# The busiest expert is taken once, behind the loop, with 192 slots

## The edit

The expert with the most tokens is found on the chip. It is left out of the loop for its first 192 tokens, and is taken once, in code of its own behind the loop. The first 128 slots (0 to 127) go as before. For slots 128 to 191 a second chain runs on the same split weights: the stationary operand of its matmuls holds the high parts of the 64 rows in columns 0 to 63 and their low parts in columns 64 to 127, and is multiplied by `w_hi` and by `w_lo`, so that a block has 8 more matmuls of 128x512. The two halves are added where the hidden rows are turned (with a stacked identity, `twice`) and at the end. If the busiest expert has more than 192 tokens, the rest of them stays as one job in the loop. The loop has then 7 jobs, plus one for each further batch of an expert; the two additions to the output behind it follow one another. The output has 128 more spare rows, which unfilled added slots are scattered to. The core of the diff (semaphores, buffers and the waits of the plain first-slot parts are left out):

```diff
+    MORE = P // 2
+    MIN_JOBS, MAX_JOBS = EXPERTS - 1, EXPERTS - 1 + 2 * SEQ // (P + 1)
+    TABLE = MAX_JOBS + 2
...
-    SPARE, N_OUT = P, 3
+    SPARE, N_OUT = 2 * P, 4
...
         @block.sync
...
+            e = sp.value_load(job_table[0:1, 0, bass.ds(jobs, 1)], min_val=0, max_val=EXPERTS - 1)
+            for b in range(RAW, EB):
+                sp.wait_ge(lo_ready, jobs * EB + (b - RAW + 1))
+                expert_block(e, b)
...
         @block.gpsimd
...
+            for n in range(2):
+                pool.dma_start(out[SEQ + n * P:SEQ + (n + 1) * P, :], xrow[:, :]).then_inc(s_out, 16)
...
+            pool.wait_ge(slots_c, 3)
+            pool.indirect_dma_start(xrow_c[:, :], None, xs_rows[:, :], bass.IndirectOffsetOnAxis(slot_from_c[:, 0:1], 0)).then_inc(s_gather_c, 16)
...
+            pool.wait_ge(y_taken, jobs * 2 + 4)
             pool.wait_ge(s_out, jobs * 16 + 16 * N_OUT)
-            pool.wait_ge(held_step, jobs * 2 + 1)
+            hold_for(jobs * 2 + 1)
+            pool.indirect_dma_start(out[:, :], bass.IndirectOffsetOnAxis(slot_now[:, 0:1], 0), ytok[:, :], None,
+                                    compute_op=ALU.add).then_inc(s_out, 16)
+            pool.wait_ge(y_taken_c, 2)
+            pool.wait_ge(s_out, jobs * 16 + 16 * N_OUT)
+            hold_for(jobs * 2 + 2)
+            pool.indirect_dma_start(out[:, :], bass.IndirectOffsetOnAxis(slot_to_c[:, 0:1], 0), xrow_c[:, :], None,
+                                    compute_op=ALU.add).then_inc(s_out, 16)
+            pool.wait_ge(s_out, jobs * 16 + 16 * (N_OUT + 2))
+            pool.wait_ge(held_step, jobs * 2 + 3)
...
         @block.tensor
...
+            pe.wait_ge(sel_c, 3)
+            for j in range(2):
+                mm = nc.tensor.matmul(psum[1][:, 0:4], psel_c[:, j, :, :], ids[:, j, 0:4], start=(j == 0), stop=(j == 1))
+            mm.then_inc(ids_c, 1)
...
+            def more_matmuls(bank, terms, w_h, w_l, first, last):
+
+                n, total = 0, 2 * len(terms)
+                for w in (w_h, w_l):
+                    for x, k, c in terms:
+                        mm = nc.tensor.matmul(bank[:, :], x, w[:, k, c:c + BANK], start=(first and n == 0), stop=(last and n == total - 1))
+                        n += 1
+                return mm
+
+            def product_last(kind, i, bank, bank_c):
+
+                for h in range(2):
+                    b = epos[kind, i, h]
+                    pe.wait_ge(lo_ready, jobs * EB + (b + 1))
+                    parts = weight_rows(w_hi, b), weight_rows(w_lo, b)
+                    ks = range(4 * h, 4 * h + 4)
+                    split_matmuls(bank, [(xg_hi[:, k * P:(k + 1) * P], xg_lo[:, k * P:(k + 1) * P], k - 4 * h, 0) for k in ks],
+                                  *parts, h == 0, h == 1)
+                    if b == 0:
+                        pe.wait_ge(ready_c, 1)
+                    more_matmuls(bank_c, [(xg_c[:, k, :], k - 4 * h, 0) for k in ks], *parts, h == 0, h == 1).then_inc(split_used, 1)
+
+            def turn_last(i):
+
+                pe.wait_ge(hid_done, jobs * FB + (i + 1))
+                for f in range(4):
+                    tr = nc.tensor.transpose(psum[0][:, f * P:(f + 1) * P], ehid[:, f * P:(f + 1) * P], ident[:, :])
+                tr.then_inc(turn_done, 1)
+                pe.wait_ge(gate_taken_c, i + 1)
+                pe.wait_ge(up_taken_c, i + 1)
+                for n, t in enumerate((gate_c, up_c)):
+                    for f in range(4):
+                        c = (4 * n + f) * MORE
+                        mm = nc.tensor.matmul(psum[1][:, c:c + MORE], t[:, f * P:(f + 1) * P], twice[:, :], start=True, stop=True)
+                mm.then_inc(hid_turned_c, 1)
+
+            def down_last(i, h):
+
+                if h == 0:
+                    pe.wait_ge(turn_ready, jobs * FB + (i + 1))
+                    pe.wait_ge(act_ready_c, i + 1)
+                    if i == 0:
+                        pe.wait_ge(y_taken, jobs * 2 + 2)
+                b = epos["d", i, h]
+                pe.wait_ge(lo_ready, jobs * EB + (b + 1))
+                parts = weight_rows(w_hi, b), weight_rows(w_lo, b)
+                first, last = i == 0 and h == 0, i == FB - 1 and h == 1
+                for half in range(2):
+                    mm = split_matmuls(psum[6 + half], [(act_hi[:, i % 2, f * P:(f + 1) * P], act_lo[:, i % 2, f * P:(f + 1) * P], f - 2 * h, half * BANK)
+                                                        for f in range(2 * h, 2 * h + 2)], *parts, first, last)
+                if last:
+                    mm.then_inc(down_done, 1)
+                for half in range(2):
+                    mm = more_matmuls(psum[4 + half], [(act_c[:, i % 2, f, :], f - 2 * h, half * BANK) for f in range(2 * h, 2 * h + 2)],
+                                      *parts, first, last)
+                mm.then_inc(split_used, 1)
+
+            pe.wait_ge(s_gather_c, 16)
+            for k in range(KD):
+                tr = nc.tensor.transpose(psum[3][:, k * MORE:(k + 1) * MORE], xrow_c[0:MORE, k * P:(k + 1) * P], ident[0:MORE, 0:MORE])
+            tr.then_inc(turned_c, 1)
+            pe.wait_ge(x_ready, jobs * 2 + 2)
+            for i in range(FB):
+                if i > 0:
+                    pe.wait_ge(turn_ready, jobs * FB + i)
+                    pe.wait_ge(hid_done_c, i)
+                product_last("g", i, psum[0], psum[1])
+                product_last("u", i, psum[2], psum[3])
+                if i > 0:
+                    down_last(i - 1, 0)
+                turn_last(i)
+                if i > 0:
+                    down_last(i - 1, 1)
+            for h in range(2):
+                down_last(FB - 1, h)
...
         @block.scalar
...
+            act_e.wait_ge(turned_c, 1)
+            a_(xg_c[:, :, 0:MORE], psum[3][:, :].rearrange("p (k t) -> p k t", t=MORE), ACT.Copy).then_inc(high_c, 1)
+            for i in range(FB):
+                end = epos["g", i, 1]
+                high_parts_last(end + 2)
+                wait_split_used(act_e, jobs, end)
+                a_(esilu[:, i % 2, :], psum[0][:, :], ACT.Silu).then_inc(silu_done, 1)
+                a_(gate_c[:, :], psum[1][:, :], ACT.Copy).then_inc(gate_taken_c, 1)
+                high_parts_last(min(epos["u", i, 1] + 3, EB - 1))
+                act_e.wait_ge(turn_done, jobs * FB + (i + 1))
+                a_(act_hi[:, i % 2, :], psum[0][:, :], ACT.Copy).then_inc(turn_high, 1)
+                act_e.wait_ge(hid_turned_c, i + 1)
+                a_(silu_c[:, :, :], psum[1][:, 0:4 * MORE].rearrange("p (f t) -> p f t", t=MORE), ACT.Silu).then_inc(silu_done_c, 1)
+                act_e.wait_ge(hid_done_c, i + 1)
+                a_(act_c[:, i % 2, :, 0:MORE], hid_c[:, :, :], ACT.Copy).then_inc(act_high_c, 1)
+            high_parts_last(EB - 1)
+            act_e.wait_ge(s_out, jobs * 16 + 16 * N_OUT)
+            act_e.wait_ge(slots_ready, jobs * 5 + 5)
+            act_e.wait_ge(down_done, 1)
+            for half in range(2):
+                a_(ytok[:, half * BANK:(half + 1) * BANK], psum[6 + half][:, :], ACT.Copy, scale=gate_now[:, 0:1]).then_inc(y_taken, 1)
+            wait_split_used(act_e, jobs, EB - 1)
+            for half in range(2):
+                a_(y_c[0:MORE, half, :], psum[4 + half][MORE:P, :], ACT.Copy, scale=slot_sums_c[MORE:P, 3:4]).then_inc(y_half_c, 1)
...
         @block.vector
...
+            steps.did(v.max(most[:, :], counts[:, 1, :]))
+            steps.did(v.tensor_scalar(counts[:, 2, :], counts[:, 0, :], float(P), 1.0, ALU.is_gt, ALU.add))
+            steps.settle()
+            steps.did(v.max_index(most_at[:, :], most[:, :], counts[:, 1, :]))
+            steps.did(v.scalar_tensor_tensor(counts[:, 3, :], counts[:, 0, :], float(P + MORE), counts[:, 2, :], ALU.is_gt, ALU.subtract))
+            steps.settle()
+            steps.did(v.tensor_copy(busiest[:, :], most_at[:, :]))
+            steps.settle()
+            steps.did(v.scalar_tensor_tensor(counts[:, 3, :], iota_f[:, 0:EXPERTS], busiest[:, 0:1], counts[:, 3, :], ALU.is_equal, ALU.mult))
+            steps.did(v.tensor_scalar(past_end[:, :], busiest[:, 0:1], -float(EXPERTS), None, ALU.add))
+            steps.settle()
+            steps.did(v.tensor_tensor(cum[:, 0, EXPERTS:], counts[:, 2, :], counts[:, 3, :], ALU.add))
...
+            jobs = dve.value_load(n_jobs[0:1, 0:1], min_val=MIN_JOBS, max_val=MAX_JOBS)
+            e = dve.value_load(job_table[0:1, 0, bass.ds(jobs, 1)], min_val=0, max_val=EXPERTS - 1)
+            more = iota_f[:, P:P + MORE].unsqueeze(1).broadcast_to([P, 2, MORE])
+            for j in range(2):
+                v.tensor_scalar(psel_c[:, j, :, :], more, pos[:, j, bass.ds(e, 1)], mask[:, j, bass.ds(e, 1)],
+                                ALU.is_equal, ALU.mult).then_inc(sel_c, 1)
+            v.tensor_copy(ids[:, :, 3:4], comb[:, :, bass.ds(e, 1)]).then_inc(sel_c, 1)
...
+            dve.wait_ge(high_c, 1)
```

(176 more changed lines are left out.)

## What the kernel has to compute

```python
def moe_swiglu(h, w_router, b_router, w_e_gate, w_e_up, w_e_down):
    B, L, D = h.shape                                  # 1, 272, 1024; only the 256 tokens are needed
    hf = h.reshape(B * L, D)
    logits = (hf @ w_router).astype(jnp.float32) + b_router.astype(jnp.float32)
    top_v, top_i = lax.top_k(logits, TOP_K)            # 2 of 8
    gates = jax.nn.softmax(top_v, axis=-1)
    combine = jnp.sum(jax.nn.one_hot(top_i, N_EXPERTS, dtype=jnp.float32) * gates[..., None], axis=1)
    out = jnp.zeros((B * L, D), jnp.float32)
    for e in range(N_EXPERTS):
        y = swiglu(hf, w_e_gate[e], w_e_up[e], w_e_down[e])   # (silu(x wg) * (x wu)) wd, 1024 -> 3584 -> 1024
        out = out + combine[:, e:e + 1] * y.astype(jnp.float32)
    return out.astype(h.dtype).reshape(B, L, D)
```

## The kernel as it stood

| | before |
|---|---|
| time, median of 3 runs | 1839.99 us (1839.53 to 1840.37) |
| time of the profiled execution | 1838.9 us |
| its span in the trace | 1837.0 us |
| TensorE matmul busy | 1759.6 us (96%), 9882 instructions |
| VectorE busy | 1403.8 us (76%) |
| ScalarE busy | 1130.7 us (62%) |
| GpSimd busy | 326.4 us (18%) |
| HBM read | 505.34 MB, mean 279 GB/s over the span |

### Profiler output for the unedited kernel

How to read it: one execution, slowest core, us unless ns; L and a number is a source line. 1 busy time by engine, 2 the same in 40 slices (tenths; PEclk the granted TensorE clock), 3 DMA queues, 4 the chain that set the end, 5 groups by cost and what they waited for, 6 DMA issues and landing times.

```text
span 1837.0 us, 26247 instructions
## 1 busy us (share of the span) xinstructions
PE 1759.6 (96%) x9882; PEld 1532.0 (83%) x9882; DVE 1403.8 (76%) x1400; ACT 1130.7 (62%) x995; POOL 326.4 (18%) x130
## 2 busy tenths in 40 slices
PE   7899989999898988999999999999999999999997
PEld 6888889999897888788888888888888888888885
DVE  7984553550499555888888888888888888888887
ACT  4344544344334453777777777777777777777775
POOL 0133325777112430010010100100001001010010
PEclk9999999999999998999999999999999999999998
DMA  6442344555454346899999999999999999999994
GB/s 222 152 138 92 115 138 138 165 170 171 153 161 134 98 136 231 309 384 360 398 369 367 382 381 376 379 351 388 386 373 388 362 379 376 366 386 382 375 384 178
DMA packets 144253, 514.12 MB, mean 280 GB/s; under 512 B 8208, under 2 KB 81984, under 8 KB 95424
## 3 DMA queue, kind: packets, MB, share of 16 engines
q1 hardware_dynamic: 140208, 498.80, 72.3%
q0 software_dynamic: 3984, 14.45, 2.8%
HBM read 505.34 MB, written 7.88 MB: 279 GB/s over the span
## 4 chain that ended last, share of the span: by engine, by line
PE 65%; DVE 3%; ACT 1%; issue 1%; DMA 0%; ACTq 0%; POOL 0%; POOLq 0%; DVEq 0%
PE bank L1009 57%; PE bank L762 4%; PE bank L1054 1%; DVE bank L1460 1%; PE bank L1064 0%; ACT w_hi L1108 0%; DVE w_lo L1329 0%; PE bank L1027 0%; DMA out_y<-ytok,slot_now 0%; PE bank L872 0%; ACT gates L1220 0%; PE bank L895 0%; PE bank L896 0%; DVE gates L1557 0%; PE bank L1016 0%
## 5 line engine op out<-in xcount | busy, mean ns | idle before, releaser
L1675 DVE TENSOR_TENSOR w_lo<-raw,w_hi 128x2048 fp32r<-128x2048 f32 x381 | 867.3, 2290 | 117.9 <-ACT w_hi L1275 117.6
L1275 ACT ACTIVATE w_hi<-raw 128x2048 fp32r<-128x2048 f32 x378 | 727.9, 1926 | 212.6 <-PE bank L1009 212.6
L1009 PE MATMUL bank<-w_hi,xg_hi 128*128 128x512 f32 x1008 | 399.8, 397 | 1.2 <-DVE xg_lo L1682 1.2
L1009 PE MATMUL bank<-w_hi,xg_lo 128*128 128x512 f32 x1008 | 394.2, 391 | 0.0
L762 PE MATMUL bank<-hn_hi,w_hi 128*128 128x272 f32 (+1 forms) x1152 | 346.3, 301 | 20.4 <-DVE hn_lo L1353 8.6
L762 PE MATMUL bank<-hn_hi,w_lo 128*128 128x272 f32 (+1 forms) x1152 | 336.7, 292 | 0.0
L762 PE MATMUL bank<-hn_lo,w_hi 128*128 128x272 f32 (+1 forms) x1152 | 336.0, 292 | 0.0
L690 POOL TENSOR_TENSOR w_lo<-raw,w_hi 128x2048 fp32r<-128x2048 f32 (+1 forms) x53 | 240.9, 4563 | 261.4 <-ACT w_hi L1108 261.4
L1009 PE MATMUL bank<-w_lo,xg_hi 128*128 128x512 f32 x1008 | 272.0, 392 | 0.0
L762 PEld LDWEIGHTS bank<-hn_hi,w_hi 128*128 128x128 f32 x1152 | 222.6, 193 | 28.5 <-issue 19.4
L1108 ACT ACTIVATE w_hi<-raw 128x2048 fp32r<-128x2048 f32 (+1 forms) x92 | 173.4, 1888 | 90.0 <-PE bank L762 53.1
(11 more groups left out here) (268 smaller groups left out, 1764.3 us busy)
## 6 DMA issues: line engine op xcount, KB each, us to landing
raw<-in_w_e SPq DMA_DIRECT2D x381, 1024.0 KB, 7.1
raw<-in_w_in SPq DMA_DIRECT2D x42, 1024.0 KB, 5.0
raw<-in_w_ff_gate SPq DMA_DIRECT2D x11, 1024.0 KB, 5.3
raw<-in_w_ff_up SPq DMA_DIRECT2D x11, 1024.0 KB, 5.2
raw<-in_w_ff_down SPq DMA_DIRECT2D x10, 1024.0 KB, 5.0
raw<-in_w_out SPq DMA_DIRECT2D x8, 1024.0 KB, 4.8
raw<-in_w_attn_o SPq DMA_DIRECT2D x4, 1024.0 KB, 4.9
fbm<-f_rows POOLq DMA_DIRECT2D x2, 1088.0 KB, 6.5
```

Source lines behind the costliest of these rows:

```text
L1009: mm = nc.tensor.matmul(bank[:, :], lhs, w[:, k, c:c + BANK], start=(first and n == 0), stop=(last and n == total - 1))
L1275: a_(w_hi[:, b % SPLIT, :], raw[:, b % RAW, :], ACT.Copy).then_inc(hi_ready, 1)
L1675: v.tensor_tensor(w_lo[:, b % SPLIT, :], raw[:, b % RAW, :], w_hi[:, b % SPLIT, :].bitcast(F32), ALU.subtract).then_inc(lo_ready, 1)
```

## Timing with the edit

The kernel needs nearly the same time, 0.14% less.

The change gained almost nothing: 1836.66 us (median of 20 runs, 1834.09 to 1840.48) after 1839.15 us (20 runs, 1836.93 to 1843.59), a ratio of 0.9986 (95% interval 0.998 to 0.9993). The two profiled spans are all but equal, 1837.0 us before and 1836.9 us after.

What follows compares the result with a forecast made beforehand. TensorE was taken to bound the loop and the heavy job. Terms: -240 (two jobs) + 202 (heavy job) + 7 (waits) + 4 (routing) + 5 (end) = -22 us, from 1840 to about 1818 us, range 1811 to 1831.

Steps and rivals of the forecast that it cites:

- One expert is taken twice; two jobs of the loop go, one heavy one comes: Expert loop: two jobs removed, 239.8 us; one job with 20 matmuls per block for 12 added, about 202 us.
- The case of over 192 tokens: Busiest expert exceeds 192 tokens: loop keeps 8 jobs, heavy one only adds, about 1938 us; chance one in ten.
- TensorE bounds the loop: Expert loop: TensorE busy in all 119.9 us of a job at full clock; DMA not waited for, VectorE and ScalarE have slack.
- 229 ns a matmul, in the loop as before and in the last job: Expert matmuls: 72 take 16.51 us, 229 ns each; the heavy job's 42 x 20 therefore take 192.4 us.
- The 56 added turning matmuls take half of one with 128 columns, 0.11 us each, 6 us: Heavy last job: 56 added small turning matmuls moving 64 columns, priced at half of 6.36/32, 6 us.
- Waits of 7 us in the last job: Heavy last job: about 4 us uncovered in its first step, about 3 us for the change from loop to tail.
- 4 us more before the loop: Routing before the loop: some twenty more small VectorE operations and register loads while TensorE waits, estimated 4 us.
- 5 us more at the end: After the last matmul: second scatter of 6.0 us with its issue, behind the first, less 1.8 us overlapped matmuls.

## Afterwards

### Why the prediction was wrong

The forecast was 1818 us, 22 us less; it came to 1836.66 us, 2.5 us less. **The main cause: the change's new small buffers pushed the stationary operands of the expert matmuls (`xg_hi`, `xg_lo`, `act_hi`, `act_lo`) from byte 182592 to 183520 of the partition, and there every matmul of 128x512 takes 234.2 ns instead of 229.2.** With the kernel before left as it was, and only these four operands (with small routing tables behind them, which the loop doesn't read) put at 183520, its matmuls took 234.2 ns too and the kernel 1862.4 us instead of 1839.0. With the changed kernel left as it was and only they put at another address, 190848, its matmuls took 227.1 ns and the kernel 1812.4 us. The loop has 7 x 504 = 3528 such matmuls and the last job 840, of which 336 use added operands that took 234 ns too, at an address of their own. 5.0 ns each are 17.6 + 4.2 = 22 us, about what the change should have given.

Step by step:

- **One expert is taken twice; two jobs of the loop go, one heavy one comes: right.** Weight blocks split fell from 381 to 336, which is 8 jobs. The case of over 192 tokens, held at one in ten, didn't come.
- **TensorE bounds the loop: right.** It is busy in all 120 of 120 us at full clock, before and after, and so nothing hid the 5 ns.
- **229 ns a matmul, in the loop as before and in the last job: the step that failed.** The price was taken over from the old layout as if it belonged to the instruction. It belonged to the instruction and its operand's address, and the sum left the addresses out. The runs showed 234.2 ns at the new address, and 227.1 to 234.2 ns with nothing but the address changed. It cost 17.6 us in the loop, which the sum had left unchanged, and 4.2 us in the last job.
- **The 56 added turning matmuls take half of one with 128 columns, 0.11 us each, 6 us: mis-sized.** They took 1.73 us per step, 0.22 us each, 12.1 us in all. The trace records each of these fp32 matmuls of the code twice: 8 in a step are 16 records, and the 32 records of 6.36 us before the loop, from which the price was taken, are 16 matmuls of 0.40 us. The 56 were counted in the code and the price by record. The halving was no better founded, though by luck it came near: half of 0.40 is 0.20 us, but those 6.36 us ran at a mean granted clock of 0.58. The rows of the same gather after the change, its own matmuls alone, show 10 records in 2.0 us at 0.50 and 11 in 1.0 us at 1.00, so at full clock one of the code with 128 columns takes about 0.2 us (an estimate from these rows), as much as one with 64. Halving for the columns made up for the clock. (Half of 6.36/32 is also 0.10 and not 0.11 us.) Before, all engines; then after, only the gather's matmuls:

```profile
736.60:742.90 6.30, 6.30 (x34) 6.30 (x35) 4.12 (x11) 3.02 (x3) 0.19 (x1) 0.58 0.42 170
```

```profile
737.80:739.80 2.00, 2.00 (x10) 2.00 (x11) 0.50 0.87 348
...
741.00:742.00 1.00, 1.00 (x11) 1.00 (x10) 1.00 0.06 21
```

- **Waits of 7 us in the last job: right in sum, in part by luck.** The turn of the added rows took 0.6 us, the wait for their split 1.3 us, and in step 0 the waits on VectorE's `ehid` (0.9 us) and `hid_c` (1.9 us) stand uncovered, as forecast: 4.7 us. The 12 matmuls behind them took 4.33 us for 2.81, at a mean granted clock of 0.67, between the two levels of 1.2 and 2.4 GHz; in the 3 us before, TensorE had been busy for 1.28 us. That 1.5 us wasn't forecast, and makes 6.2 us in all. It isn't the same each time: with all the overlaid buffers 32 bytes later, the same 12 took 3.04 us at 1.00, and with the four operands at 190848 they took 5.49 us at 0.50.
- **4 us more before the loop: right in size, but mostly by luck.** The loop begins 2.4 us later (746.88 for 744.43 us). Only 1.3 us of it are the routing's: from the start of its matmuls to that of the loop it is 13.76 us for 12.44, with VectorE reading two register values (1.85 us idle) ahead of the last rows' split. The other 1.1 us arose before that, and is scatter: in the five profiled executions of the old program, the buffers moved or not, those matmuls start anywhere from 731.3 to 736.0 us, and in that of the change at 733.1. TensorE had been busy for 3.90 of the 6.8 us before the loop, and its clock stood at 0.55 from 747.7 to 751.3 us, where it was 1.00 before. The first 72 matmuls took 18.66 us, 1.8 more than later ones; before it was 16.75, 0.25 more. That is another 1.5 us, which wasn't forecast.
- **5 us more at the end: wrong in sign.** It is 11.8 us behind the last matmul for 13.5. The forecast let the second scatter wait for the first to land; by the code it waits only for those before, and it was issued 2.5 us behind the first. And it overlooked that the old loop's last pass split three blocks for nobody, one of them in ScalarE's queue ahead of the result (1.9 us).

The misses add up: 17.6 + 4.2 + 6.1 (turns) - 6.7 (end) - 0.8 (waits) - 0.1 (start) = 20.3 us, of the 22 us between the forecast gain and that of the spans; the rest isn't accounted for. The misses at the turns and at the end nearly cancel, which is luck.

### What to carry to other kernels

An edit that allocates anything ahead of hot buffers also moves them, and can give or take more than the edit itself: print the addresses of both versions, and compare the spacing of untouched matmuls before explaining a difference. Here it is worth fixing the stationary operands' address by hand and trying a few, since another address gave the old kernel 8.5 us (with its other overlaid buffers moved as well) and the new one 24 us. A price read from a stretch holds for its clock, so read the granted clock beside it. And when a tail is priced, read which wait each of its transfers really has.

### What the runs showed of the hardware

- The spacing of fp32r matmuls of 128x512, each with its own 128x128 stationary operand, went from 227.1 to 234.2 ns with nothing but the byte address of the stationary operands, in steps of 32 bytes and in no plain order: 229.2 at 182592, 233.1 at 182624, 227.1 at 182656, 234.2 at 183520, 232.4 at 183552. An odd multiple of 32 was slow each time, but 183552, a multiple of 256, was slower than 182592, only one of 64. Where two addresses lay a multiple of 1024 apart, the spacing was the same: 227.1 ns at 182656 and 190848, 234 at 183520 and 159968, 232.4 and 232.5 at 183552 and 160000 (the added matmuls of the last job ran at 159968 and 160000). So the traces agree with a dependence on the address modulo 1024 or a divisor of it; with three pairs that is a guess, not shown. Both pairs of operands show the effect (the blocks of gate and up, and those of down, went from 2.81 to 2.74 us for 12 matmuls when the four moved to 190848). Whether the high or the low parts matter more, whether the distance to the moving operand (`w_hi`, `w_lo`) counts, and what the rule is, stays open; I didn't vary those. The moved buffers that are not stationary operands of these matmuls made no difference: 1856.3 us with everything overlaid 32 bytes later, 1856.9 with only the stationary operands and the tables behind them.
- It does not need traffic: at 2 GB/s of DMA and with VectorE half idle the spacing was the same 234 ns as at 366 GB/s.
- In one matmul's row it is easy to miss: a median of 397 ns for 392 (`w_hi` by `xg_hi`), and the loads of the stationary operand at 188 ns in both. In the spacing the same 5 ns are 2%.
- The Trainium skill ("TensorE: Matmul & The Clock Gate", "Back-to-back issue gap") says that in a stream of weight loads and matmuls the spacing is set by both operations, not by the matmul alone. The traces agree in this: only the stationary side was moved, and the spacing followed. The figure of about 131 ns that it gives for 512 columns is not that of these fp32r matmuls, which took 227.1 ns at the best address; the measurement decides.
- The Trainium skill ("SBUF — State Buffer", "Operand start alignment") lets an operand start at any multiple of its element size, and says that this is about legality and not about speed. All addresses here are legal by it, and their speed differed by 3%.
